# Layer 1's neighbourhood attention: value projections in every second step of a head pair, and TensorE's repeated waits for an Exp left out

## The edit

Value projections of a pair move from the third unit of steps 0, 1, 2, 3 (units 2, 5, 8, 11) to that of steps 0, 2, 4, 6 (units 2, 8, 14, 20), for the pairs 0 to 5 that have them. Their evacuation by VectorE ("ve") moves from units 3, 6, 9, 12 to 3, 9, 15, 21, and the order of bank 7's users follows. The work is the same. Besides, three waits of TensorE for an Exp are left out, which a wait for the same or a later Exp at the head of the iteration already covers.

```diff
@@ tasks1(g): j is the step of a pair, r the unit in it
-                if c < 6 and 1 <= j <= 4:
-                    out.append(("ve", c // 2 + 1, (c % 2) * 4 + j - 1))
+                if c < 6 and j % 2:
+                    out.append(("ve", c // 2 + 1, (c % 2) * 4 + j // 2))
...
             if r == 2:
...
-                if c < 6 and j < 4:
-                    out.append(("va", c // 2 + 1, (c % 2) * 4 + j))
+                if c < 6 and j % 2 == 0:
+                    out.append(("va", c // 2 + 1, (c % 2) * 4 + j // 2))
@@ scores1(g)
-                if g >= 2:
-                    eng.wait_ge(e1.sem, e1.at(g - 2))
@@ values1(g)
                 if kind == "p":
-                    eng.wait_ge(e1.sem, e1.at(g))
...
                 elif kind == "c":
-                    eng.wait_ge(e1.sem, e1.at(g))
```

## The program it belongs to

```python
def na_qkv(h, w_in, na_q_norm, na_k_norm):
    q, k, v = jnp.split(h @ w_in, 3, axis=-1)
    ...
    return rms_norm(q.reshape(shp), na_q_norm), rms_norm(k.reshape(shp), na_k_norm), v.reshape(shp)

def neighbourhood_attention(q, k, v, k_ctx, v_ctx, rel_bias):
    ...
        s_loc = jnp.einsum('bqhd,bikhd->bhqik', qr, kb, ...) * scale + bias[None]
        s_ctx = jnp.einsum('bqhd,blhd->bhql', qr, k_ctx, ...) * scale
        s = jnp.concatenate([s_loc.reshape(...), s_ctx], axis=-1)
        p = jax.nn.softmax(s, axis=-1).astype(v.dtype)
        ...
        return (jnp.einsum('bhqik,bikhd->bqhd', p_loc, vb) + jnp.einsum('bhql,blhd->bqhd', p_ctx, v_ctx))
```

## Baseline

| | |
|---|---|
| time, median of 3 runs (lowest to highest) | 2121.47 us (2118.8 to 2123.16) |
| profiled execution, span of its slowest core (core 4) | 2129.1 us |
| spans of the 8 cores in it | 2109.5 to 2129.1 us |
| busy share over the span: PE, DVE, ACT, POOL | 91%, 60%, 51%, 17% |
| chain that ended last: PE, DVE, ACT | 78%, 6%, 5% |
| layer 1's attention loop, core 4 | about 1360 to 1733 us |
| PE waits in 1410 to 1733 us: for ACT's E | 17.5 us, 22 times |
| PE waits in 1410 to 1733 us: for DVE's PL | 10.2 us, 10 times |
| PE waits in 1410 to 1733 us: marked issue | 1.5 us, 8 times |

### One profiled run, no edit

How to read it: one execution, slowest core, us unless ns; L and a number is a source line. 1 busy time by engine, 2 the same in 40 slices (tenths; PEclk the granted TensorE clock), 3 DMA queues, 4 the chain that set the end, 5 groups by cost and what they waited for, 6 DMA issues and landing times.

```text
span 2129.1 us, 32093 instructions; the slowest of 8 cores (2109.5 to 2129.1 us)
## 1 busy us (share of the span) xinstructions
PE 1929.9 (91%) x9628; PEld 861.4 (40%) x9628; DVE 1274.9 (60%) x1853; ACT 1090.0 (51%) x1463; POOL 359.7 (17%) x340
## 2 busy tenths in 40 slices
PE   2898878999999999999999997899988799999998
PEld 1344423444343334444444443444444334444443
DVE  1455645655556627566666686467777747556657
ACT  3344556888988975411111125477888845221120
POOL 2312253433334104000000024000001002000000
PEclk9899979999999999999999996779999969999999
DMA  9831131768686321422222245122214342332333
GB/s 192 159 59 26 29 73 47 122 104 127 109 119 114 118 58 27 58 40 40 40 41 40 40 90 120 26 50 60 50 41 72 64 133 40 44 56 40 47 53 119
DMA packets 108321, 153.61 MB, mean 72 GB/s; under 512 B 14208, under 2 KB 70464, under 8 KB 106624
## 3 DMA queue, kind: packets, MB, share of 16 engines
q0 software_dynamic: 72224, 82.38, 28.8%
q1 hardware_dynamic: 35936, 69.19, 11.1%
HBM read 216.58 MB, written 17.33 MB: 110 GB/s over the span
## 4 chain that ended last, share of the span: by engine, by line
PE 78%; DVE 6%; issue 6%; ACT 5%; DMA 2%; another core or an unknown queue 1%; POOL 1%; DVEq 0%; ACTq 0%; SPq 0%; POOLq 0%
PE psum L690 78%; DMA x_b<-xall 2%; DVE x L1402 2%; ACT h_mlp L1877 1%; ACT E L1876 1%; DVE tmp_m L1402 1%; DVE PL L1405 1%; DVE KTL L1402 1%; POOL sq L2247 0%; ACT rs_h L1877 0%; DVE KT L1402 0%; ACT sstat L1876 0%; DVE ssk L1480 0%; DVE rot L1402 0%
## 5 line engine op out<-in xcount | busy, mean ns | idle before, releaser
L690 PE MATMUL psum<-h_mlp,w 128*128 128x512 bf16 (+1 forms) x2240 | 510.8, 384 | 10.2 <-ACT relu L1876 8.5
L1876 ACT ACTIVATE PT<-psum 128x1024 bf16<-128x1024 f32 (+1 forms) x440 | 422.8, 988 | 72.8 <-PE psum L690 65.7
L1876 ACT ACTIVATE relu<-psum 128x512 f32<-128x512 f32 (+1 forms) x224 | 131.5, 589 | 516.0 <-PE psum L690 504.1
L690 PE MATMUL psum<-act,w 128*128 128x512 bf16 (+1 forms) x1792 | 384.3, 376 | 7.7 <-DVE xT L1402 7.7
L690 PEld LDWEIGHTS psum<-h_mlp,w 128*128 128x128 bf16 x2240 | 221.0, 100 | 272.1 <-issue 42.0
L1405 DVE TENSOR_TENSOR act<-relu 128x512 bf16<-128x512 f32 (+1 forms) x224 | 152.2, 683 | 223.3 <-ACT relu L1876 223.3
L690 PE MATMUL psum<-QT,KT 96*128 96x512 bf16 (+2 forms) x896 | 256.9, 369 | 30.0 <-issue 17.3
L690 PEld LDWEIGHTS psum<-act,w 128*128 128x128 bf16 x1792 | 175.4, 98 | 213.8 <-issue 10.2
L690 PE MATMUL psum<-PT,Vh 128*128 128x512 bf16 (+2 forms) x896 | 257.2, 369 | 0.6 <-ACT PT L1876 0.6
L1402 DVE SCALAR_TENSOR_TENSOR xT<-psum,mods,xT 128x512 f32<-128x512 f32 (+1 forms) x288 | 207.4, 732 | 32.1 <-PE psum L690 9.3
L1402 DVE SCALAR_TENSOR_TENSOR x<-psum,mods,x 128x512 f32<-128x512 f32 x216 | 159.3, 749 | 34.8 <-PE psum L690 15.3
(11 more groups left out here) (181 smaller groups left out, 2090.8 us busy)
## 6 DMA issues: line engine op xcount, KB each, us to landing
w<-w_mlp POOLq DMA_DIRECT2D x32, 1024.0 KB, 14.7
w<-w_ada POOLq DMA_DIRECT2D x24, 1024.0 KB, 14.0
x_b<-xall POOLq DMA_DIRECT2D x9, 1024.0 KB, 15.8
T<-rbt SPq DMA_DIRECT2D x16, 512.0 KB, 4.0
RA<-scr_k SPq DMA_DIRECT2D x40, 192.0 KB, 5.2
xT<-xall SPq DMA_DIRECT2D x3, 2048.0 KB, 16.8
x<-scr_x SPq DMA_DIRECT2D x3, 2048.0 KB, 29.4
RB<-scr_k SPq DMA_DIRECT2D x40, 128.0 KB, 5.6
```

The source lines that it names most:

```text
L690: return eng.matmul(out, lhsT=lhsT, rhs=rhs, start=start, stop=stop)
L1876: return eng.activation(out=out, in_=in_, func=func, scale=scale)
```

## On the chip

About level: a run takes 0.15% less time than it did.

| | before | after |
|---|---|---|
| time, median | 2121.68 us | 2119.01 us |
| ratio to before, 95% interval | | 0.9985 [0.9978, 0.9992] |
| profiled execution, slowest core | 2129.1 us (core 4) | 2116.7 us (core 5) |
| PE, DVE, ACT busy over the span | 91%, 60%, 51% | 90%, 60%, 51% |

The kernel is 2.7 us faster, 0.15%, where 12.6 us were forecast.

What follows compares the result with a forecast made beforehand. TensorE was taken to bound each pair up to unit 13, ScalarE the rest. Four pairs at 2.9 us plus 1 us for pair 1 gave 12.6 us, hence 2109 us, 8 in 10 between 2103 and 2117.

Steps and rivals of the forecast that it cites:

- The half that TensorE bounds gets 3.4 us shorter: Up to unit 13 of a pair: taking out the blocks at units 5 and 11 saves 2 x 1.7 = 3.4 us.
- The half that ScalarE bounds stays as long: From unit 13 to the pair's end: ScalarE's row of activations sets the length, so blocks at units 14 and 20 add nothing.
- 0.5 us comes back at the pair's end, where the block's own evacuation stands behind a normalization and a key evacuation: Unit 20's block: the next sum of squares and scores wait for its late evacuation on VectorE, costing 0.5 us a pair.
- Net 2.9 us a pair: Each pair at full clock, pairs 2 to 5, gets 2.9 us shorter: 3.4 us saved, 0.5 us back.
- Pair 0 has nothing to fill, its clock is 0.79: Pair 0 gains nothing: at clock 0.79 TensorE is busy 38.95 of 40 us.
- The left-out waits are already met, 0 to 1 us: The three dropped Exp waits are already met when TensorE reaches them, so leaving them out gains 0 to 1 us.
- The way to a slower kernel: Evacuations at units 15 and 21 delay bias products and bank 7, some 2 us a block; about 2127 us, slower 0.04.

## Review

### Why the prediction was wrong: the vacated steps had a second limit just behind PE's work

The change moved two of four value projection blocks of each head pair from steps where TensorE was the limit to steps where it waited for ScalarE. Forecast were 2109 us with a range of 2103 to 2117; measured were 2119.01 us, 0.9985 [0.9978, 0.9992] of the time before.

**The main cause.** Taking a block of 1.7 us out of a step did not make the pair 1.7 us shorter. The next step's key or query projection needs a PSUM bank that VectorE frees only after a row of dependent work: sum of squares on TensorE, Ln and Exp on ScalarE, two multiplications on VectorE. The block had hidden that row. Without it, iterations 5 and 6 of an undisturbed pair went from 4.56 to 3.92 us and iterations 11 and 12 from 4.62 to 4.28 us: 0.98 us where 3.4 were forecast. The block put at the pair's end took 0.93 us of that back, so a pair gained 0.08 us (46.40 to 46.32). TensorE's wait for ScalarE's Exps fell from 21.2 to 4.0 us on one core, and its waits for VectorE's key, query and value evacuations rose from 3.5 to 23.7 us. Runs on both kernels show that the evacuations hold these steps. With a part of the key and query evacuation left out, an undisturbed pair of the change went from 46.32 to 44.93 us, and one of the kernel before only from 46.40 to 45.86 us. With VectorE's key and query evacuations put ahead of its output copies and normalizations, and no work taken away, a pair of the change went from 46.32 to 44.77 us and the kernel to 2100.40 us. Both edits shortened iterations 5, 6, 11 and 12 of the change (8.20 us) to 7.42 and 6.99 us, and left those of the kernel before at 9.18 us: there the block still hid VectorE.

How VectorE's order made it late is seen at unit 12 after the change, on core 5. VectorE's timeline, then ScalarE's:

```profile
1515.64 1.96 DVE L1403 TENSOR_TENSOR PL<-E,T 128x448 bf16<-128x448 f32 x6
1519.83 0.69 DVE L1822 COPY raw<-psum 128x512 f32<-128x512 f32 x1 [2.23 <-PE psum L690]
1520.44 1.50 DVE L1400 SCALAR_TENSOR_TENSOR QTL<-psum,vec,rs_h 64x512 bf16<-64x512 f32 x2
```

```profile
1517.84 0.63 ACT L1874 ACTIVATE rs_h<-rs_h 128x512 f32<-128x512 f32 x1
```

The factor for QTL was ready at 1518.47 us. VectorE stood idle for 2.23 us, because the output copy, first in its order, waited for TensorE; QTL followed it, 2 us late, and TensorE waited 0.82 us for QTL. This fits the Trainium skill, page "TensorE: Matmul & The Clock Gate", section "Architectural detail: the array is 16× 32×32, not 1× 128×128", which has VectorE take its queue strictly in order.

In the kernel before VectorE was just as late in that place, but TensorE was busy with the block until 1525.78 us (core 1, TensorE's row first):

```profile
1523.75 2.03 PE L690 MATMUL psum<-w,h_mlp 128*128 128x256 bf16 x16
```

```profile
1524.69 1.50 DVE L1402 SCALAR_TENSOR_TENSOR QTL<-psum,vec,rs_h 64x512 bf16<-64x512 f32 x2
```

At unit 6 it was other work that stood ahead of KTL, whose factor was ready at 1506.14 us: a normalization and the product that writes the key's output k_out (core 5 after the change). TensorE waited 0.96 us.

```profile
1505.47 1.38 DVE L1403 TENSOR_TENSOR attn<-raw,rden 64x512 bf16<-64x512 f32 x2
1506.88 0.75 DVE L1400 SCALAR_TENSOR_TENSOR k_out<-psum,vec,rs_h 128x512 f32<-128x512 f32 x1
1507.55 1.50 DVE L1400 SCALAR_TENSOR_TENSOR KTL<-psum,vec,rs_h 64x512 bf16<-64x512 f32 x2
```

**Step by step.**
- "The half that TensorE bounds gets 3.4 us shorter": wrong, 0.98 us. This is the step that failed. The block itself had its size (iteration 5 went from 2.71 to 0.97 us), but the iteration behind each block grew, iteration 6 from 1.85 to 2.95 us and iteration 12 from 2.06 to 3.58 us, in waits for VectorE. The rows read ahead showed that ScalarE idled there and TensorE was busy; they could not show who comes next once TensorE is faster. The order in which the engines hand a bank round could.
- "The half that ScalarE bounds stays as long": right. Iterations 14 to 17 took 7.26 us before and 7.23 after with 1.7 us more matmuls in them, iterations 18 and 19 took 5.43 us both times, and also with VectorE's order or work changed.
- "0.5 us comes back at the pair's end, where the block's own evacuation stands behind a normalization and a key evacuation": right in kind, under-sized, 0.93 us (iterations 20, 21 and the next pair's 0, 5.84 to 6.77 us, with a wait of 0.7 to 0.8 us for the value evacuation). TensorE's idle time behind the block's place was 0.44 and 1.09 us before, so 1.5 of the block's 1.7 us fitted in and the new wait came on top. The 1.09 us was itself a wait for VectorE: with VectorE's evacuations put ahead in both kernels only the 0.44 us was left to fill, and the block cost 1.25 us (4.53 to 5.78 us).
- Net 2.9 us a pair was forecast; 0.08 us came in pair 3.
- "Pair 0 has nothing to fill, its clock is 0.79": wrong. The 0.79 was read on one of two such cores in one execution. On undisturbed cores pair 0 ran at full clock and gained most of all pairs, 44.98 to 43.42 us. The left-out waits alone brought it to 44.54 us.
- "The left-out waits are already met, 0 to 1 us": not settled. Alone they gave 0.9995 [0.9971, 1.002] with pairs 1 and 3 unchanged at 46.40 us, but seven of the eight executions in that ratio had a median of 2118.25 us against 2122.10 us for the kernel before, which is nearer 4 us. The new order alone gave 0.9982 [0.9972, 0.9993], as much as the whole change.
- The way to a slower kernel named bank 7 and VectorE's products. Its terms, twice 2 us against 3.4 us gained, make 0.6 us a pair; the rest up to 2127 us was given no size. The waits for the value evacuation did grow (2.3 to 5.7 us on one core), the waits for the products fell (9.3 to 5.4 us).

**Where the 3 us did come from.** This is only known in part. The sum of pairs 0 to 6 without disturbance is 0.3 us shorter (322.5 to 322.2 us). The other 2.9 us of the 3.2 us between the means of six cores (327.0 to 323.8 us) go with the clock: the time at half clock in these pairs fell from 22.2 to 5.8 us a core, and from 1360 to 1620 us the granted clock was 0.97 or 0.98 on those cores with the old order and 0.99 or 1.00 with the new. In the old order TensorE's waits stood together at the pair's end (7.16 us busy of 10 on one core, pair 1 into 2), and a stretch at 1.2 GHz of about 6.8 us followed, which made that pair 2.9 us longer. In the new order TensorE was busy 8.76 us of the same 10. Apart from the two cores of the kernel before that ran long at about 0.8, the same values stood in the traces of all kernels with the old order (0.97 to 0.98, one core 0.99) and with the new one (0.99 to 1.00), with VectorE's order changed or its work cut too. That the grouping of waits lowers the clock is not shown: no run changed it alone, and on another core of the kernel before the same waits (7.10 us busy of 10) were followed by full clock. Nor is it shown which half of the edit brought the 3 us, as the left-out waits alone (median 2118.25 us of seven executions) and the new order alone (2118.28 us) each came out as fast as both together.

### What to carry to other kernels

Before filler work is moved out of a step that one engine bounds, find what that step hides: follow the buffer or bank that the next step needs back through the other engines, and compare that path's length with what remains of the step. Idle time that only changes its releaser (here 17 us less of waiting for ScalarE and 20 us more of waiting for VectorE) says that two paths were nearly equal, and the next thing to change is the order in the queue of the engine that is now named: putting work whose inputs are ready ahead of work that waits for a slower engine was worth about six times the change itself (the ratio went from 0.9985 to 0.9893, where the change had brought it from 1 to 0.9985). Look at more than one core before a clock is put into a sum.

### What the runs showed of the hardware that was not expected

Short stretches at half clock came in a stage where PE was busy about 90% of the time, and their number hardly followed the amount of idle time: an undisturbed pair 3 had 4.7 us of it before and 4.4 us after, and the clock in the stage went from 0.97 or 0.98 to 0.99 or 1.00. Nor did the grouping of the idle time settle it: 7.16 busy of 10 us were followed by 6.8 us at half clock on core 1, and 7.10 of 10 in the same place by full clock on core 0. Most stretches cost little: pairs 0 to 6 had 16.4 us less of half clock after the change and were 3.2 us shorter.

A granted clock that is neither full nor half appeared as well: on core 4 of the kernel before it was 0.81 from 1362.5 to 1403.4 us and from 1406.8 to 1446.0 us. In the last pair, which has no projections, the clock was 0.56 with the change and 0.83 with VectorE reordered, and the pair took 38.0 and 30.9 us on core 1.
